# A 32-expert mixture layer on one core: spare products at the start, the last output projection in quarters, routing by replaced maxima, and the residual added late

## What was changed

- While the tokens arrive, TensorE does 11 products of the identity matrix whose result nobody reads.
- The first sum of squares is shared: ScalarE takes columns 0 to 511, the vector engine columns 512 to 1023. The load of `norm_mix` moves from the main queue, where it stood between the tokens and the first block, to ScalarE's queue, ahead of ScalarE's other work. The load of the forget gate's columns moves behind block 1.
- The last piece of `mix` (chunk 1, columns 512 to 1023) becomes two quarters of 256 columns in two banks, and the residual, the squares and the transposes follow by quarters.
- `route` finds the chosen experts with `match_replace` on the four largest values and a comparison, in place of a count of ties.
- The four products that put h into the sum banks ahead of item 0 (`sums_start`) go. The normalised tokens, times their rms on a diagonal matrix, are added in the fifth and sixth item from the end.
- `scaled_rows` writes the same values, walking them in another order.

```diff
+WARM = 11
 # sync engine (main DMA queue)
-            sp.dma_start(first_gain, norm_mix[0]...).then_inc(mixgain_in, 16)
             for n, (_, c0, _) in enumerate(BLOCKS):
                 sp.dma_start(block_sb(n), w_in_v[:, :, c0:c0 + BN]).then_inc(block_in[n], 16)
-                if n == 0:
+                if n == 1:
                     sp.dma_start(wff_cols, ...).then_inc(ff_in, 16)
...
-                    sp.wait_ge(mix_mm, 3)
+                    sp.wait_ge(mix_mm, 4)
                 sp.dma_start(w2_slots(1, g), w2_half[1, :, g, :]).then_inc(w2_in[1][g], 16)
-            sp.wait_ge(h_taken, 1)
+            sp.wait_ge(h1T_mm, 4)
             sp.wait_ge(xn2_ready, TC)
             sp.dma_start(w1_early[2], w1_v[1, :, 1, 0, :]).then_inc(early_in[2], 16)
 # scalar engine
+            act.dma_start(first_gain, norm_mix[0]...).then_inc(mixgain_in, 16)
-                act.activation(xn[:, c, :], h[:, c, :], ACT.Square, accum_out=ss[:, c:c + 1]).then_inc(sumsq, 1)
+                act.activation(xn[:, c, row_half[0]], h[:, c, row_half[0]], ACT.Square, scale=D ** -0.5,
+                               accum_out=ss[:, c:c + 1]).then_inc(sumsq, 1)
...
-               act.activation(xn[:, c, :].rearrange("t (a j p) -> t a p j", j=2, p=P),
-                              h[:, c, :].rearrange("t (a p j) -> t a p j", j=2, p=P), ACT.Copy,
+               act.activation(xn[:, c, :].rearrange("t (a j p) -> t a j p", j=2, p=P),
+                              h[:, c, :].rearrange("t (a p j) -> t a j p", j=2, p=P), ACT.Copy,
...
+            for g in range(2):
+                quarter = slice(512 + g * 256, 768 + g * 256)
+                act.wait_ge(h1_ready, 3 + g)
+                act.activation(xn[:, 1, quarter], h[:, 1, quarter], ACT.Square, scale=D ** -0.5,
+                               accum_out=ss_rest[:, g:g + 1]).then_inc(sumsq2, 1)
 # vector engine
+                dve.tensor_tensor_reduce(out=xn[:, c, row_half[1]], in0=v, in1=v, scale=1.0 / D, scalar=EPS, op0=ALU.mult,
+                                         op1=ALU.add, accum_out=ss_half[:, c:c + 1]).then_inc(sumsq_half, 1)
...
                 link(dve.max(out=top8[:, c, :], in_=logit[:, c, :]))
+                link(dve.memset(top8[:, c, TOPK:8], 3e38))
+                link(dve.match_replace(out=rest[:, c, :], in_to_replace=top8[:, c, :], in_values=logit[:, c, :],
+                                       imm_value=NEG))
+                dve.tensor_tensor(chosen_b[:, c, :], rest[:, c, :], logit[:, c, :], ALU.not_equal).then_inc(chosen_ready, 1)
-                dve.tensor_scalar(strict[:, c, :], logit[:, c, :], fourth, None, ALU.is_gt)
-                link(dve.tensor_scalar(tie[:, c, :], logit[:, c, :], fourth, None, ALU.is_equal))
-                dve.tensor_reduce(nstrict[:, c:c + 1], strict[:, c, :], AX, ALU.add)
-                link(dve.tensor_tensor_scan(tie_n[:, c, :], ones_bf[:, 0:E], tie[:, c, :], 0.0, ALU.mult, ALU.add))
-                link(dve.tensor_scalar(need[:, c:c + 1], nstrict[:, c:c + 1], -1.0, float(TOPK), ALU.mult, ALU.add))
-                link(dve.scalar_tensor_tensor(out=tie[:, c, :], in0=tie_n[:, c, :], scalar=need[:, c:c + 1],
-                                              in1=tie[:, c, :], op0=ALU.is_le, op1=ALU.mult))
-                dve.tensor_tensor(chosen_b[:, c, :], strict[:, c, :], tie[:, c, :], ALU.add).then_inc(chosen_ready, 1)
...
+            for g in range(2):
+                quarter = slice(512 + g * 256, 768 + g * 256)
+                dve.wait_ge(mix_mm, 3 + g)
+                dve.tensor_tensor(h[:, 1, quarter], h[:, 1, quarter], psum[:, (4, 2)[g], 0:256], ALU.add).then_inc(h1_ready, 1)
...
+            link(dve.reciprocal(std, rstd))
+            for c in range(TC):
+                ins = dve.tensor_scalar(diag[:, c, :], ident[:, :], std[:, c:c + 1], None, ALU.mult)
+            ins.then_inc(diag_ready, 1)
             activate(0, reuse=False)
 # tensor engine
             pe.wait_ge(ident_ready, 1)
+            for _ in range(WARM):
+                pe.matmul(psum[:, 7, 0:P], ident[:, :], ident[:, :], start=True, stop=True)
...
+            def mix_quarter(g, chunks):
+                for k in chunks:
+                    last = pe.matmul(psum[:, (4, 2)[g], 0:256], oT[k - k % 2][:, k % 2, P:T],
+                                     w2_ring[:, 1, WOUT_SLOT[k], 512 + g * 256:768 + g * 256], start=k == 6, stop=k == 3)
+                return last
...
-            mix(1, (4, 5, 2, 3), (1,)).then_inc(mix_mm, 1)
-            pe.wait_ge(top_ready, 1)
-            sums_start(0, 0)
+            for g in range(2):
+                mix_quarter(g, (4, 5, 2, 3)).then_inc(mix_mm, 1)
...
-            sums_start(0, 1)
-            sums_start(1, 0)
...
-            sums_start(1, 1).then_inc(h_taken, 1)
...
+            def residual(c):
+                pe.wait_ge(diag_ready, 1)
+                for g in range(2):
+                    pe.matmul(psum[:, SUM[c] + g, :], diag[:, c, :],
+                              xn[:, c, row_half[g]].rearrange("t (a j p) -> t a p j", j=2, p=P), start=False, stop=False)
...
-            with pe.Fori(2, pairs - 2) as j:
+            with pe.Fori(2, pairs - 3) as j:
                 i = j * 2
                 item(i, 0, 8 * i + 16)
                 item(i + 1, 1, 8 * i + 16)
+            item(n - 6, 0, 8 * n - 32, before=0)
+            item(n - 5, 1, 8 * n - 32, before=1)
             item(n - 4, 0, 8 * n - 16, bias=True)
```

More of the change, by code:

```diff
@@ L190, in build @@
         logit = take(TC, E)
-        strict = take(TC, E)
-        tie = take(TC, E)
-        tie_n = take(TC, E)
+        rest = take(TC, E)
         chosen = take(TC, E)
@@ L202, in build @@
         w1_early = [w1_extra[:, 0:2 * F], w1_extra[:, 2 * F:4 * F], w1_more[:, 0:2 * F], w1_more[:, 2 * F:4 * F]]
-        SUM, UP, DOWN, ROWS, LOGIT = (0, 3), 6, 5, 2, (0, 6)
+        SUM, UP, DOWN, ROWS, LOGIT = (0, 3), 6, 5, 2, ((5, T), (6, 0))
         xg = gain_b[:, 0:512]
+        diag = wr_sb[:, :, :].rearrange("p k e -> p (k e)").rearrange("p (c n) -> p c n", c=TC)
         def row_of(hd, c):
@@ L225, in build @@
         negmax = cols(16)
+        std = cols(2)
         lbraw, lbe, lbp, lb, one_lb = cols(2), cols(2), cols(2), cols(2), cols(2)
@@ L228, in build @@
         top8 = cols(16).rearrange("p (c k) -> p c k", c=TC)
-        nstrict, need, negtop, gsum, ginv = cols(2), cols(2), cols(2), cols(2), cols(2)
+        negtop, gsum, ginv = cols(2), cols(2), cols(2)
         nmax, over = cols(1), cols(3)
-        first_gain, moe_gain, ss_rest = cols(KC), cols(KC), cols(1)
+        first_gain, moe_gain, ss_rest = cols(KC), cols(KC), cols(2)
         row_gain = cols(KC).rearrange("p (a j) -> p a j", j=2)
+        ss_half = cols(TC)
         last_ss = cols(4)
@@ L254, in build @@
         masks_ready = sem("masks_ready")
-        sumsq, rstd_ready, xn_ready, xT_done, hT_act, hT_dve = (
-            sem("sumsq"), sem("rstd_ready"), sem("xn_ready"), sem("xT_done"), sem("hT_act"), sem("hT_dve"))
+        sumsq, sumsq_half, rstd_ready, xn_ready, xT_done, hT_act, hT_dve = (
+            sem("sumsq"), sem("sumsq_half"), sem("rstd_ready"), sem("xn_ready"), sem("xT_done"), sem("hT_act"), sem("hT_dve"))
         ff_done, ff_z, ff_ln, fox_lr = sem("ff_done"), sem("ff_z"), sem("ff_ln"), sem("fox_lr")
@@ L292, in build @@
             sem("glu_ready"), sem("lin_ready"), sem("sig_ready"), sem("gated"), sem("act_ready"))
-        y_ready, h_taken, rank_read = sem("y_ready"), sem("h_taken"), sem("rank_read")
+        y_ready, diag_ready, rank_read = sem("y_ready"), sem("diag_ready"), sem("rank_read")
         w1_used, w2_used = sem("w1_used"), sem("w2_used")
@@ L325, in _ @@
                 sp.dma_start(h[:, c, :], x_v[:, c, :]).then_inc(x_in[c], 16)
-            sp.dma_start(first_gain, norm_mix[0].rearrange("(k p) -> p k", p=P), allow_slow_non_contiguous=True
-                         ).then_inc(mixgain_in, 16)
             for n, (_, c0, _) in enumerate(BLOCKS):
                 sp.dma_start(block_sb(n), w_in_v[:, :, c0:c0 + BN]).then_inc(block_in[n], 16)
-                if n == 0:
+                if n == 1:
                     sp.dma_start(wff_cols, w_in_v[:, :, FF_COL:FF_COL + FOX_H]).then_inc(ff_in, 16)
@@ L496, in _ @@
                 pool.wait_ge(sumsq, c + 1)
-                link(pool.tensor_scalar(ms[:, c:c + 1], ss[:, c:c + 1], 1.0 / D, EPS, ALU.mult, ALU.add))
+                pool.wait_ge(sumsq_half, c + 1)
+                link(pool.tensor_tensor(ms[:, c:c + 1], ss[:, c:c + 1], ss_half[:, c:c + 1], ALU.add))
                 pool.tensor_tensor(rstd[:, c:c + 1], ms[:, c:c + 1], neg_half[:, 0:1], ALU.pow).then_inc(rstd_ready, 1)
@@ L582, in _ @@
             pool.wait_ge(fox_rstd, 2)
[L584 to L587, removed]
             pool.wait_ge(late_in, 80)
[L590 to L594, removed]
+            pool.wait_ge(sumsq2, 1)
+            link(pool.tensor_scalar(ms[:, 0:1], ss[:, 0:1], 1.0, EPS, ALU.mult, ALU.add))
```

(100 more changed lines are left out.)

## The program it belongs to

```python
for l in range(DEPTH):                                   # DEPTH = 1
    h = h + mixer(rmsnorm(h, norm_mix[l]), w_in[l], ...) # FoX attention | HGRN2 | causal pooling, then @ w_out
    h = h + moe(rmsnorm(h, norm_moe[l]), w_router[l], b_router[l], w1[l], b1[l], w2[l], b2[l])
return rmsnorm(h, norm_final)

# moe
logits = xt @ w_router + b_router                        # (256, 32)
top_val, top_idx = lax.top_k(logits, 4)
gate = softmax(top_val)
hh = xb @ w1[e] + b1[e]
glu, lin = minimum(hh[:, 0::2], 7), clip(hh[:, 1::2], -7, 7)
y = (glu * sigmoid(1.702 * glu) * (lin + 1)) @ w2[e] + b2[e]
```

## Baseline

| what | value |
|---|---|
| median of 3 runs | 1077.89 us |
| the profiled execution | 1078.21 us |
| its span in the profile | 1076.5 us |
| TensorE (PE) busy | 1005.4 us, 93% |
| DMA moved | 422.39 MB, mean 392 GB/s |
| chain that ended last | DMA 50%, PE 48% |
| first product with w1 | at 160.10 us |
| items without a wait for DMA in the chain (182 to 333 us) | 26.2 us each |
| items that wait for DMA (333 to 652 us) | 29.4 us each |

### One profiled run, no edit

How to read it: one execution, slowest core, us unless ns; L and a number is a source line. 1 busy time by engine, 2 the same in 40 slices (tenths; PEclk the granted TensorE clock), 3 DMA queues, 4 the chain that set the end, 5 groups by cost and what they waited for, 6 DMA issues and landing times.

```text
span 1076.5 us, 12142 instructions
## 1 busy us (share of the span) xinstructions
PE 1005.4 (93%) x4859; PEld 415.3 (39%) x4859; DVE 239.2 (22%) x549; ACT 144.7 (13%) x278; POOL 39.7 (4%) x100
## 2 busy tenths in 40 slices
PE   7999999999999999999999999999999999999996
PEld 6888653333333333332333333333333332233332
DVE  3774433111111111111111111111111111111112
ACT  4332230111111101100011111111110110001112
POOL 6040100000000000000000000000000000000000
PEclk9999999999999999999999999999999999999999
DMA  9942778999999999999999999999999999999995
GB/s 294 347 166 87 251 298 341 422 415 426 428 429 428 429 429 429 429 429 429 429 429 429 429 429 428 428 429 429 429 429 427 429 429 429 429 427 427 428 424 231
DMA packets 49641, 422.39 MB, mean 392 GB/s; under 512 B 10290, under 2 KB 21938, under 8 KB 24018
## 3 DMA queue, kind: packets, MB, share of 16 engines
q1 hardware_dynamic: 47842, 421.47, 94.5%
q10 hardware_dynamic: 1776, 0.60, 0.2%
HBM read 420.61 MB, written 1.05 MB: 392 GB/s over the span
## 4 chain that ended last, share of the span: by engine, by line
DMA 50%; PE 48%; DVE 1%; issue 1%; ACT 0%; SPq 0%; POOL 0%; POOLq 0%; DVEq 0%
DMA w_ring<-in_w_dram 50%; PE psum L1563 21%; PE psum L1310 7%; PE psum L1584 7%; PE psum L1437 3%; PE psum L1604 2%; PE psum L1530 1%; PE psum L1333 1%; PE psum L1732 1%; PE psum L1545 1%; PE psum L1355 1%; PE psum L1557 0%; PE psum L1538 0%; PE psum L1521 0%; PE psum L1469 0%
## 5 line engine op out<-in xcount | busy, mean ns | idle before, releaser
L1563 PE MATMUL psum<-w_ring,arena 128*64 128x512 f32 x1976 | 442.7, 595 | 50.5 <-DMA w_ring<-in_w_dram 49.4
L1563 PEld LDWEIGHTS psum<-w_ring,arena 128*64 128x64 f32 x1976 | 137.0, 136 | 336.7 <-issue 227.2
L1584 PE MATMUL psum<-w_ring,arena 128*64 128x512 f32 x992 | 219.7, 595 | 2.0
L1147 DVE TENSOR_SCALAR arena<-psum 128x512 f32<-128x512 f32 x31 | 21.4, 691 | 660.4 <-PE psum L1563 660.4
L1584 PEld LDWEIGHTS psum<-w_ring,arena 128*64 128x64 f32 x992 | 69.4, 137 | 132.3 <-issue 127.5
L773 ACT ACTIVATE arena<-arena 128x512 f32<-128x512 f32 x31 | 19.5, 630 | 510.8 <-DVE arena L1147 510.8
L1604 PE MATMUL psum<-arena 64*128 64x512 f32 x248 | 61.6, 615 | 0.0
L1530 PE MATMUL psum<-xn,arena 128*64 128x512 f32 x248 | 58.5, 592 | 0.0
L1310 PE MATMUL psum<-arena,w_ring 128*128 128x256 f32 x224 | 51.8, 388 | 0.0
L777 ACT ACTIVATE arena<-psum 128x512 f32<-128x512 f32 x32 | 19.1, 597 | 214.6 <-PE psum L1584 209.7
L1310 PEld LDWEIGHTS psum<-arena,w_ring 128*128 128x128 f32 x224 | 42.7, 193 | 7.1 <-issue 0.4
(11 more groups left out here) (273 smaller groups left out, 546.9 us busy)
## 6 DMA issues: line engine op xcount, KB each, us to landing
w_ring<-in_w_dram SPq DMA_DIRECT2D x181, 2048.0 KB, 24.2
w_ring<-in_w_dram SPq DMA_DIRECT2D x14, 1024.0 KB, 6.8
w_ring<-in_w_in_dram SPq DMA_DIRECT2D x11, 1024.0 KB, 12.4
arena<-in_w_dram SPq DMA_DIRECT2D x3, 2048.0 KB, 15.5
w_ring<-in_w_out_dram SPq DMA_DIRECT2D x4, 1024.0 KB, 12.7
arena<-in_w_dram SPq DMA_DIRECT2D x2, 1024.0 KB, 6.8
arena<-in_x_dram SPq DMA_DIRECT2D x2, 512.0 KB, 3.8
out_dram<-xn SPq DMA_DIRECT2D x4, 256.0 KB, 2.3
```

What stands on the lines that cost most here:

```text
L1147: dve.tensor_scalar(glu, pairs[:, :, 0], LIMIT, None, ALU.min).then_inc(glu_ready, 1)
L1563: last = pe.matmul(psum[g * SLOTS:(g + 1) * SLOTS, UP + q, :], xe[:, k, :], w[:, g * F + q * 512:g * F + (q + 1) * 512], start=False, stop ...
L1584: last = pe.matmul(psum[g * SLOTS:(g + 1) * SLOTS, DOWN, :], actT[:, k % 4, (k // 4) * SLOTS:(k // 4 + 1) * SLOTS], w2_ring[:, b, k, g * 5 ...
```

## Measured

The edit hardly moved the run time (+0.20%).

| | kernel before | changed kernel |
|---|---|---|
| median of 19 runs each | 1077.14 us | 1079.04 us |
| lowest to highest | 1075.35 to 1078.28 us | 1077.03 to 1081.30 us |
| ratio | | 1.0020, 95% interval 1.0014 to 1.0027 |
| profiled execution and its span | 1078.21 us, 1076.5 us | 1078.73 us, 1077.0 us |

The change cost 1.9 us.

What follows compares the result with a forecast made beforehand. The prediction took the kernel as bound by DMA, saturated from about 190 us at 427 to 429 GB/s, its beginning set by the first items. It summed 1077.9 - 1.5 (start) - 3.0 (router) = 1073.4 us, 8 in 10 within 1071.2 to 1076.2.

Steps and rivals of the forecast that it cites:

- the removed products: Last products putting h into the sum banks, directly ahead of the bias product: taking them out was to save 0.95 us.
- Whatever brings the first item forward brings the end forward: Loads are released by TensorE using slots, so bringing item 0 forward was to bring the end forward by the same amount.
- The router stage: From the end of mix to the first gather: quarters, shorter route chain and removed products together were to save 3.0 us.
- Residual, squares, transposes and router: From the end of mix to route(1): quarters were to shorten this tail from 3.26 us to about 2.1 us.
- The start: While tokens arrive: busy TensorE, quicker transposes and halved squares, less a charge for moved loads, were to save about 1.5 us.
- shared squares: At the start, halving the first sum of squares was to give 0.5 us.
- 1.0 us against its gains: At the start, charged for the norm_mix load sharing the DMA with the tokens and the forget columns coming later.
- The late products: Residual products in two late items: about 1.7 us in total, costing nothing, with 26.2 us of TensorE against 29.4 of weights.
- The strongest way to a slower kernel: Strided reads in the late products, or norm_mix delaying tokens and forget columns: 1081 us; slower by over 0.2% had chance 0.04.

## Looking back

### Why the prediction was wrong

**The main cause.** The clock of TensorE. The four products that the change took from the stretch ahead of the first expert had filled the time in which the vector engine picks the experts. Without them TensorE worked 3.31 us of the 5 from 150 to 155 us (before: 5.00), the granted clock went to 0.50, and the first gather and the first half of the first up took 12.3 us instead of 8.95. That is 3.35 us lost where the shorter router stage had won 2.3. The other executions fit: those of the three kernels that idle there (the changed one, the one without the late products, the kernel before without the early ones), 35 in all, have mean granted clocks of 0.990 to 0.995, the 42 of the kernel before that were timed beside them 0.995 to 0.999 (the changed kernel with seven unread products in the idle time 0.993 to 0.999). Taking the same four products out of the kernel before, with nothing of the change put in, made it 3.8 us slower (1080.51 us, ratio 1.0035); putting seven unread products into the idle time of the changed kernel brought the clock back to 1.00 in its trace and the time from 1079.04 to 1076.25 us. The Trainium skill ("TensorE: Matmul & The Clock Gate", section "HAM oscillation — how this bites in real kernels") describes an engine that idles in a wait for DMA and then begins the next products at half rate. The trace agrees, with 0.50 from 158 to 162 us; the waits here were for the vector engine, and 1.22 and 0.45 us of them were enough, where the case in the Trainium skill has longer ones.

**The step that failed.** The prediction booked the removed products as 0.95 us of pure gain and took every later piece at its old duration. Measured were 0.51 us of gain, and 3.35 us lost in the gather and the first up behind it. It read them as work on the chain, and not as what kept the clock granted behind them.

**Whatever brings the first item forward brings the end forward.** This held to about 1 us either way, and it is why the clock's loss reached the end: from the second gather to the end of the span all eight traces took 908.5 to 910.5 us. From mix's end to the second gather the kernel before took 16.1 us (in both traces), the changed one 17.1, the changed one with seven unread products in the idle time 13.8. With the four early products taken out of the kernel before, the second gather came 3.8 us later than in its second trace, and the span was 4.3 us longer.

**The router stage, 3.0 us.** Mix in quarters, a shorter `route` and no early products were to bring the first gather 3.0 us nearer to mix. The mechanism was right, the size off: 2.3 us from mix's end to the gather (4.79 us against 7.13). Residual, squares, transposes and router gave 0.94 us (forecast 1.2), `route` 0.89 us (0.9). Where 0.95 us was forecast for the removed products, 0.51 came: the gather now waits for the vector engine, which makes the ranks and the one-hot matrix.

**The start, 1.5 us.** Unread products while the tokens arrive and shared squares were to save 1.5 us. Wrong. With the new start alone the kernel before took 1077.71 us (ratio 1.0002, at best 0.9993), and without it the changed kernel with the seven unread products 1075.89 us instead of 1076.25 (ratios 0.9987 and 0.9993). The prediction took 1.06 us from one trace's slow first records (4.71 us); a second trace of the same kernel had 3.46. The second half of the tokens lands at least 0.7 us later, with `norm_mix` loaded beside them, and the 11 unread products did not keep the clock up: in three of four traces the 16 transposes still took 3.44 to 3.53 us, against 3.32 to 3.65 without them. The forecast had set 1.0 us against its gains; the runs show all of them gone.

**The late products, nothing.** The products that add the tokens in two late items were to hide behind the weights. Nearly right: without them the changed kernel took 1078.81 us (ratio 1.0014) against 1079.04 (1.0020), a difference within the intervals. Their size was off: the forecast had 1.7 us for all four, and TensorE spent 2.42 and 2.43 us on them in the two items. A record takes 703 ns with the rows read at a stride, where the four early products had 592. The two items still start 29.3 us apart, as they wait for weights.

**The side that won.** The strongest way to a slower kernel was named as strided reads or a held-back start. It was neither, though the strided reads did cost TensorE time that the wait for weights hid, and the clock was not named at all. Its rows were at hand: TensorE at work 5.00 of the 5 us from 150 to 155, and the four products that were to go, between 150.88 and 157.6 us, had 4.1 us of its time.

**What stays open.** The changed kernel is 1.9 us slower by the medians. Its one trace, set against the second trace of the kernel before, shows 1.3 us of this at the second gather (167.09 against 165.77) and 2.5 us at the end. The further 1.2 us go with a wait in the last item, for its second pair of `w1` chunks:

```profile
1044.84 3.65 PE L1585 MATMUL psum<-w_ring,arena 128*64 128x512 f32 x16 [1.75 <-DMA w_ring<-in_w_dram]
```

The kernel before waits there 0.3 us at most, in both traces. All three kernels traced with the late products wait 1.2 to 1.8 us, and the changed kernel without them 0.3, which would fit a small cost of the late products; but the kernel before without the early products waits 1.3 us too. With one trace of each this stays open. The other executions of the changed kernel have mean granted clocks of 0.991 to 0.995, its trace 0.995; where the others lost more was not traced.

### What to carry to other kernels

Before taking a product off TensorE, look at what it does behind it: if the engine then idles in a wait ahead of dense work, price that work at the half clock as well. A few unread products in such a wait are cheap (the seven here put the gather 0.2 us later behind mix, 4.99 us instead of 4.79, for 2.8 us back), but look at the clock of every execution, as they may not hold it. For a stage of a few us at the start, read two traces before booking a gain of one.

### What the runs showed of the hardware

The clock fell after short gaps: in the changed kernel the chain has TensorE waiting 1.2 us for the experts and 0.45 us for the one-hot matrix, among narrow router products (32 columns). The granted clock was 1.00 up to 155 us, 0.87 in the next microsecond, 0.50 from 156 to 162, and 1.00 again from 163 us, although TensorE had been at work without a gap since 154.79.

At the start, the full clock came at different points in different executions. The Trainium skill ("TensorE: Matmul & The Clock Gate", section "What you observe") states that the point at which full rate comes differs from run to run, by about 0.5 us either way. The traces show more than that: the first 16 projection records of the old start took 4.71, 3.50, 4.37 and 3.46 us in four traces. The 1.25 us between the longest and the shortest are, as an estimate, 2.5 us of later full rate, since half of the time at the half clock is lost; here the measurement decides.

Even the kernel before lost the clock once, in the second trace, behind the bias products of the fourth item from the end, with TensorE at work without a gap since 963.7 us. The stretch from 960 to 980 us has 0.91, that from 973 to 976 us 0.50, and the combine takes 3.42 us instead of 1.92; the chain:

```profile
969.05 3.62 PE psum L1612 x8
972.67 3.42 PE psum L1604 x8
```

The order in which ScalarE walks a row mattered. `scaled_rows` reads and writes the same 1024 values, and took 2.10 us with the pair index innermost, where the writes jump by 128 values, and 1.22 us with it outside, where they run straight and the reads take every second value:

```profile
152.23 1.22 ACT L731 ACTIVATE xn<-arena,small 128x1024 f32<-128x1024 f32 x1 [1.22 <-POOL small L594]
```
